# Token order in place of chunk order for the raw keys and values that feed the compression matmuls

**Profiler page.** How to read it: one execution, slowest core, us unless ns; L and a number is a source line. 1 busy time by engine, 2 the same in 40 slices (tenths; PEclk the granted TensorE clock), 3 DMA queues, 4 the chain that set the end, 5 groups by cost and what they waited for, 6 DMA issues and landing times.

```text
span 842.5 us, 10234 instructions
## 1 busy us (share of the span) xinstructions
PE 720.6 (86%) x3647; PEld 373.2 (44%) x3647; DVE 203.0 (24%) x575; ACT 152.2 (18%) x363; POOL 182.4 (22%) x188
## 2 busy tenths in 40 slices
PE   6999999999988999499999997877777877877883
PEld 6788788778666446333333322222222222222220
DVE  2421305628495114710110101001001001001020
ACT  5223423033635211110000000000000000000000
POOL 5010000333000000123243241322232232232221
PEclk9999999999989999699999999999999999999998
DMA  9652942021700993499999999999999999999992
GB/s 302 123 152 69 280 159 59 1 77 34 268 1 5 391 420 140 160 348 414 408 408 417 402 406 412 418 408 414 413 408 412 416 409 412 415 414 410 415 413 73
DMA packets 76885, 246.52 MB, mean 293 GB/s; under 512 B 24944, under 2 KB 44303, under 8 KB 52235
## 3 DMA queue, kind: packets, MB, share of 16 engines
q1 hardware_dynamic: 63697, 230.96, 69.3%
q0 software_dynamic: 11776, 8.58, 4.6%
q10 hardware_dynamic: 1378, 6.54, 1.9%
HBM read 239.95 MB, written 24.92 MB: 314 GB/s over the span
## 4 chain that ended last, share of the span: by engine, by line
PE 42%; SPq 37%; DMA 9%; DVE 5%; issue 3%; ACT 2%; POOL 1%; ACTq 0%; POOLq 0%; DVEq 0%
PE bank L1111 40%; SPq L588 25%; SPq L595 11%; DMA reg_a<-in_exp_w_gu 3%; DMA reg_b<-in_exp_w_gu 3%; PE bank L1114 2%; DMA ffn_in<-reg_x 1%; DMA reg_x<-in_x_prompt 1%; DVE reg_a L1897 1%; DVE reg_y L2107 1%; DVE reg_b L1672 1%; DVE small L1857 1%; ACT reg_y L1094 0%; DVE reg_y L1904 0%; POOL small L693 0%
## 5 line engine op out<-in xcount | busy, mean ns | idle before, releaser
L1111 PE MATMUL bank<-reg_w,reg_y 128*64 128x512 f32 (+2 forms) x512 | 136.8, 572 | 15.7 <-DMA reg_w<-in_exp_w_gu 15.7
L1111 PE MATMUL bank<-reg_a,reg_y 128*64 128x512 f32 x528 | 122.8, 600 | 22.7 <-DMA reg_a<-in_exp_w_gu 17.0
L1111 PE MATMUL bank<-reg_b,reg_y 128*64 128x512 f32 x528 | 122.9, 600 | 21.4 <-DMA reg_b<-in_exp_w_gu 15.8
L2111 DVE TENSOR_TENSOR reg_y<-reg_y,bank 128x256 f32<-128x256 f32 x32 | 13.5, 421 | 417.1 <-ACT reg_y L1094 417.1
L1111 PEld LDWEIGHTS bank<-reg_w,reg_y 128*64 128x64 f32 (+2 forms) x512 | 45.3, 144 | 95.2 <-issue 54.1
L1111 PE MATMUL bank<-reg_b,reg_w 128*128 128x260 f32 x384 | 85.6, 383 | 0.0
L1111 PEld LDWEIGHTS bank<-reg_a,reg_y 128*64 128x64 f32 x528 | 34.3, 137 | 102.5 <-issue 49.4
L1111 PEld LDWEIGHTS bank<-reg_b,reg_y 128*64 128x64 f32 x528 | 34.6, 136 | 100.7 <-issue 57.8
L1111 PEld LDWEIGHTS bank<-reg_b,reg_w 128*128 128x128 f32 x384 | 72.6, 190 | 11.9 <-issue 1.0
L1114 PE MATMUL bank<-small,reg_y 128*128 128x128 f32 (+3 forms) x206 | 42.7, 317 | 24.6 <-DVE reg_y L2111 15.0
L1094 ACT ACTIVATE reg_y<-bank,small 128x256 f32<-128x256 f32 x32 | 15.2, 474 | 262.0 <-PE bank L1111 262.0
(11 more groups left out here) (357 smaller groups left out, 641.0 us busy)
## 6 DMA issues: line engine op xcount, KB each, us to landing
reg_a<-in_exp_w_gu SPq DMA_DIRECT2D x44, 1024.0 KB, 27.8
reg_b<-in_exp_w_gu SPq DMA_DIRECT2D x44, 1024.0 KB, 27.7
reg_w<-in_exp_w_gu SPq DMA_DIRECT2D x40, 1024.0 KB, 27.8
reg_a<-in_exp_w_down SPq DMA_DIRECT2D x22, 1024.0 KB, 28.1
reg_b<-in_exp_w_down SPq DMA_DIRECT2D x22, 1024.0 KB, 28.0
reg_h<-in_exp_w_down SPq DMA_DIRECT2D x20, 1024.0 KB, 27.8
reg_w<-in_w_in SPq DMA_DIRECT2D x9, 1024.0 KB, 10.7
reg_w<-in_w_out SPq DMA_DIRECT2D x2, 2048.0 KB, 11.0
```

The costliest lines, as they stand in the source:

```text
L1111: return eng.matmul(out, lhsT, rhs, start=start, stop=stop, skip_group_check=True)
L2111: tt(hid[b], silu[b], bank[2 + b][:, 256:512], ALU.mult).then_inc(S["hid_made"], 1)
```

**Old kernel.**

| | before |
|---|---|
| median of 3 runs | 843.98 us |
| the profiled execution | 844.27 us, span 842.5 us |
| busy PE / PEld / DVE / ACT / POOL | 720.6 / 373.2 / 203.0 / 152.2 / 182.4 us |
| chain that ended last, largest shares | PE L1111 40%, SP's queue L588 25% and L595 11% |
| granted TensorE clock, mean | 0.982 of full speed |

**Reference program.**

```python
def comp(a, w, bias):
    ch = a[:, :nch * CMP_STRIDE].reshape(B_, nch, CMP_STRIDE, N_KV, HEAD_DIM)     # CMP_STRIDE = 16
    ch = ch.transpose(0, 1, 3, 2, 4).reshape(B_, nch, N_KV, CMP_STRIDE * HEAD_DIM)
    wr = w.reshape(R, CMP_STRIDE * HEAD_DIM, HEAD_DIM)                             # R = 2
    out = jnp.einsum('bckf,fd->bckd', ch[:, 0:ncmp], wr[0])
    for r in range(1, R):
        out = out + jnp.einsum('bckf,fd->bckd', ch[:, r:r + ncmp], wr[r])
    return out + bias
```

**Change tried.**

`raw` is kept in token order. ScalarE's copies write runs of 128 or 256 neighbouring elements, and the compression matmuls take every 16th element of `raw`, 64 B apart, as their moving operand. The number of copies and matmuls, their sizes and their order stay.

```diff
-        raw = reg_x.t[:, :].rearrange("p (c j n) -> p c j n", c=2, j=16)
+        raw = reg_x.t[:, :].rearrange("p (c t) -> p c t", c=2)
...
                 if i < 4:
                     ps = taken(eng, f"R{i}")
-                    copied(copy(raw[:, :, :, c // 16:c // 16 + 8].rearrange("p c j n -> p c n j"), ps[:, 0:256].rearrange("p (c n j) -> p c n j", c=2, j=16)), f"R{i}")
+                    copied(copy(raw[:, :, c:c + r], ps[:, 0:256].rearrange("p (g t) -> p g t", g=2)), f"R{i}")
...
                 ps = taken(eng, f"sR{b}")
-                first = N_CMP_P + N_CMP_S * b
-                copied(copy(raw[:, :, :, first:first + N_CMP_S].rearrange("p c j n -> p c n j"), ps[:, :].rearrange("p (c n j) -> p c n j", c=2, j=16)), f"sR{b}")
+                copied(copy(raw[:, :, SEQ + PAST * b:SEQ + PAST * (b + 1)], ps[:, :].rearrange("p (c t) -> p c t", c=2)), f"sR{b}")
...
                         lo = 64 * kv
-                        src = raw[lo:lo + 64, comp, j, :]
+                        src = raw[lo:lo + 64, comp, :].rearrange("p (n s) -> p n s", s=16)[:, :, j]
                         ins = mm(ps2[kv][:, 0:N_CHUNK], phi[lo:lo + 64, comp, j].rearrange("p h n -> p (h n)"), src, j == 0, j == 15)
```

**After the run.** The kernel now needs 1.2% more time.

The kernel got slower: 853.9 us median of 4 runs (852.6 to 855.01) against 844.01 us (842.81 to 844.27), a ratio of 1.0121 with a 95% interval of 1.0102 to 1.0141. That is 9.9 us.

A forecast was written before the change was run, and what follows sets the result against it. From 50 to 105 us TensorE was taken to set the pace. The sum was 843.98 - 0.8 (shorter waits for ScalarE) + 0.5 (slower compression reads) = about 843.6 us, with a range of 842.3 to 852.

The forecast's parts named there:

- no measurable change: Whole kernel: a time within 0.2% of the kernel before, given a chance of 0.49, against 0.09 faster and 0.42 slower.
- That TensorE could fetch scattered f32 at the pace of the stage: Compression stage at 95.45 us: 64 matmuls reading at 64 B instead of 4 B, taking 8.96 us, grow by 0 to 1 us.
- the experts' weight loads: Nearest case in the trace: four loads of 128 columns at 16 B, 0.56 us together, at most 1.1 ns a column.
- The other way: Compression stage: 64 B reads nearly double, adding about 8 us on the path, giving 851 us; chance of slower 0.42.
- the share on the path: From 50 to 105 us: of 5.0 us given back by twelve ScalarE copies, about 0.8 us lies on the path.
- A third wait: TensorE waiting for ScalarE before the next sample, after waits of 0.36 and 0.35 us: perhaps 0.2 us more.
- That a delay there passes to the end: Behind the key copies: about 0.8 us gained passes to the end through a chain of TensorE work and expert loads.
- The reason given: Stages behind the gain: a chain of TensorE work and expert loads released by TensorE, so about 0.8 us reaches the end.

**Why the prediction was wrong.**

The prediction was 843.6 us (its own sum gives 843.7), with no measurable change as the likeliest case; the time is 853.9 us. The main cause is that the compression matmuls, at the upper clock, fetch their moving f32 operand at half the pace once its elements lie 16 B or more apart: the stage of 64 matmuls went from 8.96 to 17.61 us, on the path of TensorE. With the plain copies kept and only the read put back to neighbouring elements, the kernel took 845.13 us against 844.69 (ratio 1.0005, 0.9985 to 1.0024); with the read at 64 B kept and ScalarE's copies slow again, it took 853.39 us (ratio 1.0119).

- **That TensorE could fetch scattered f32 at the pace of the stage: wrong, and this is the step that failed.** The prediction let the stage grow by 0 to 1 us. It grew by 8.64 us by starts of stages, from 0.875 to 17.61 / 64 / 160 = 1.72 ns for a column with two row groups at work.
- **What the step rested on was the wrong kind of row.** It took the experts' weight loads at a step of 16 B, 0.56 us for four of 128 columns, at most 1.1 ns a column, as a bound for reads of the moving operand. A moving read at that very step of 16 B took 9.06 us for 64 instructions of 160 columns on two row groups, 9.06 / 32 / 160 = 1.77 ns a column. So the pace of the strided weight loads did not carry over to the moving operand. Even taken at its word, 1.1 ns a column against 0.875 would have let the stage grow by 64 * 160 * 0.225 ns = 2.3 us, more than the 1 us allowed.
- **The other way was named with its mechanism and nearly its size.** "The step of 64 B costs TensorE's reads what scattering costs ScalarE's writes, nearly a doubling" gave 8 us and 851 us, at a chance of 0.42 for slower. It fell short by under 1 us for the stage. ScalarE's own rows came nearer, though they show writes and another engine: from 256 to 512 columns a scattered copy grew by (1092 - 627) / 256 = 1.8 ns a column, a plain one by (597 - 385) / 256 = 0.8.
- **ScalarE's copies: the size right, the share on the path too large.** They went from 1092 to 600 ns and from 627 to 394 ns, 4.9 us together. Of this 0.37 us reached TensorE, not 0.8: the idle times of 0.36 and 0.35 us before the score matmuls fell to 0.17 us, which is issue and stayed. A third wait, put at 0.2 us, was 0.17 us before and after. With ScalarE's copies made slow again under the new order, the two waits came back as 0.32 and 0.33 us.
- **That a delay there passes to the end: right.** The DMA queues were quiet in the second half of the stretched stage (share 0.20 from 105 to 110 us and 0.00 from 110 to 113), so no loads ran ahead in the added time, and nothing was caught up later: the part behind the compression took 739.97 us against 738.15. The reason given, that the later loads are released by TensorE, was not tested by itself.
- **The reasons behind the slow read, tried one by one.** At the upper clock a pair of instructions followed the one before it after 0.136 us at a step of 4 B, 0.140 at 8 B, 0.283 at 16 B, 0.290 at 32 B, 0.273 at 60 B and 0.271 at 64 B. So it is neither the distance nor a power of two. With only one row group at work a scattered instruction came every 0.271 us against 0.136 plain, so it is not two groups in each other's way either. The Trainium skill, page "SBUF — State Buffer", section "SBUF: two separate sides", under "Door 1: The DMA port swizzle", says that SBUF has lines of 16 B and that at least two hits in a line are needed for full bandwidth. By that rule 8 B is free and 16 B is not, and the steps measured here agree but for 3% at 8 B. The same passage counts a step of 4 fp32 elements as free; here that step, 16 B, cost a doubling, and the measurement decides. That lines of 16 B are the cause is not shown by itself: no step between 8 and 16 B was run.
- **The clock.** The doubling is one of the upper clock. At a granted clock of 0.50 the scattered instructions still came every 0.271 us, and plain ones about as slowly (0.32 us from pair to pair over the first four, 0.31 for scattered ones).

What stays open is the rest of the difference: the medians differ by 9.9 us (8.6 to 11.9 by the interval), the stage less ScalarE's gain by 8.64 - 0.36 = 8.3 us, so 0.3 to 3.6 us are left. In the two profiles the part behind the compression took 1.8 us longer after the change, but in the kernel with slow copies and the same slow stage it took 850.4 - 111.99 = 738.4 us, as before (738.15), and that kernel was 8.7 us slower than the kernel before beside it, just what its stage grew by (17.65 - 8.90 = 8.75). The rest is not shown to belong to the change.

**What to carry to other kernels.**

Sort a tile where it is written, once, if TensorE streams it afterwards: in this kernel an f32 moving operand whose elements lie 16 B or more apart was fetched at half pace at the upper clock, and TensorE was the engine that could least afford it, while the scattered copies cost an engine with time to spare (4.9 us of ScalarE's work, of which 0.37 us had reached TensorE). A step of two f32 elements cost 3%. Other types than f32 were not measured. Before a layout is moved from one engine's writes to another's reads, ask on which of them the end hangs, and look for a row of the same kind of access (moving operand for moving operand), not a nearby one.

**What the runs showed of the hardware that was not expected.**

- Stepping by 8 B cost a moving f32 operand 3%, stepping by 16 B somewhat more than 64 B: 0.140, 0.283 and 0.271 us from one pair of instructions to the next, against 0.136 at 4 B.
- The scattered pace did not follow TensorE's clock: 0.271 us from one instruction to the next at a granted clock of 1.00 and 0.271 at 0.50, with one row group at work at a time. The plain stage lost 0.48 us by starting at 0.50, the scattered half of it 0.10.
- In the kernel with one row group at work at a time, the granted clock fell to 0.50 at about 105 us while TensorE was busy without a break, and was back at 0.97 in the stretch from 122 us; in the changed kernel, with two groups side by side, it stayed at 1.00 through the whole stage of 17.6 us.
- Half the idle time shown as a wait for ScalarE (0.17 of 0.36 us) was a floor that came back as "issue" once the wait was gone.
